# The causal convolution's matmuls on 64x64 quarters of the PE array, with the channels permuted on the host

## What was changed

The diagonal is cut into 64x64 blocks. A matmul now reads 64 partitions, uses a 64x64 block of weights and writes 64 partitions of one bank. For each pair of channel groups and each tap there are four such matmuls, one on each quarter of the array, instead of two on the whole array; each still streams 512 columns. A bank takes its lower and its upper 64 partitions from different groups, so the host permutes blocks of 64 channels in the projection's weights, the convolution's weights and the cache (and back in the output), and the banks come out in the reference's order. TensorE signals once per pair, waits for the Silu of both groups of the pair two before, and the weights are built from `ident2`, two 64x64 identities one above the other.

```diff
+CONV_IN = np.concatenate([np.arange(64 * b, 64 * b + 64) for p in range(6) for b in (4 * p, 4 * p + 3, 4 * p + 1, 4 * p + 2)])
-    diag = sb("diag", [128, 48, 128], BF16)
+    ident2 = sb("ident2", [128, 64], BF16)
+    diag = sb("diag", [128, 48, 64], BF16)
-    pe_conv, ac_conv = ev("pe_conv", 12), ev("ac_conv", 12)
+    pe_conv, ac_conv = ev("pe_conv", 6), ev("ac_conv", 12)
 # TensorE, conv(t)
-            for m in range(12):
-                w.wait_ge(*ac_xbc.at(i, m))
+            for m in range(0, 12, 2):
+                w.wait_ge(*ac_xbc.at(i, m + 1))
                 if m >= 4:
-                    w.wait_ge(*ac_conv.at(i, m - 4))
+                    w.wait_ge(*ac_conv.at(i, m - 3))
                 else:
-                    w.wait_ge(*ac_u.at(i, 4 + m))
+                    w.wait_ge(*ac_u.at(i, 5 + m))
+                lo = bank(m % 4)[:, 0:T].rearrange("p (s l) -> p s l", s=S)
+                hi = bank(m % 4 + 1)[:, 0:T].rearrange("p (s l) -> p s l", s=S)
                 for k in range(4):
-                    if t.p:
-                        ins = mm(bank(m % 4)[:, 0:T], diag[:, k * 12 + m, :], Xv[:, m, 0, k:k + L], k, 4)
-                    else:
-                        ins = mm(bank(m % 4)[:, 0:T].rearrange("p (s l) -> p s l", s=S), diag[:, k * 12 + m, :],
-                                 Xv[:, m, :, k:k + L], k, 4)
+                    j = k * 12 + m
+                    mm(lo[0:64], diag[0:64, j, :], Xv[0:64, m, :, k:k + L], k, 4)
+                    mm(hi[64:128], diag[64:128, j, :], Xv[64:128, m, :, k:k + L], k, 4)
+                    mm(lo[64:128], diag[0:64, j + 1, :], Xv[0:64, m + 1, :, k:k + L], k, 4)
+                    ins = mm(hi[0:64], diag[64:128, j + 1, :], Xv[64:128, m + 1, :, k:k + L], k, 4)
                 ins.then_inc(pe_conv.sem, 1)
 # ScalarE
             for m in range(12):
-                w.wait_ge(*pe_conv.at(i, m))
+                w.wait_ge(*pe_conv.at(i, m // 2))
 # GpSimd, once
+        e.tensor_tensor(out=ident2[:, :], in0=ident_b[:, 0:64], in1=ident_b[:, 64:128], op=ALU.add).then_inc(k_, 1)
         for j in range(48):
-            ins = e.tensor_scalar(out=diag[:, j, :], in0=ident_b[:, :], ...
+            ins = e.tensor_scalar(out=diag[:, j, :], in0=ident2[:, :], ...
 # host
+    w_in[:, 2048:3584] = w_in[:, 2048 + CONV_IN]
```

More of the change, by code:

```diff
@@ L1158, in gpsimd_program @@
                 e.memset(corr[:, g, t_:t_ + 1], float(wd) / float(t_ + 1))
+        e.tensor_tensor(out=ident2[:, :], in0=ident_b[:, 0:64], in1=ident_b[:, 64:128], op=ALU.add).then_inc(k_, 1)
+        w.wait_ge(k_, 6)
         for j in range(48):
-            ins = e.tensor_scalar(out=diag[:, j, :], in0=ident_b[:, :], scalar1=vecs[:, V_CW + j:V_CW + j + 1],
+            ins = e.tensor_scalar(out=diag[:, j, :], in0=ident2[:, :], scalar1=vecs[:, V_CW + j:V_CW + j + 1],
                                   scalar2=None, op0=ALU.mult)
@@ L1169, in halo @@
             elif i > 0:
-                w.wait_ge(*pe_conv.at(0, 11))
+                w.wait_ge(*pe_conv.at(0, 5))
                 w.wait_ge(*dv_pl.at(0, 13))
@@ L1438, in prep_shared @@
     w_ada = f(inp["w_ada"][0])
-    w_in = f(inp["w_in"][0])
+    w_in = f(inp["w_in"][0]).copy()
+    w_in[:, 2048:3584] = w_in[:, 2048 + CONV_IN]
     sh = {}
@@ L1458, in prep_shared @@
     for k in range(4):
-        vecs[:, V_CW + k * 12:V_CW + (k + 1) * 12] = _fm(cw[k], 12)
+        vecs[:, V_CW + k * 12:V_CW + (k + 1) * 12] = _fm(cw[k][CONV_IN], 12)
     vecs[:, V_CB:V_CB + 12] = _fm(inp["conv_b"][0], 12)
@@ L1481, in prep_core @@
     m["cpool"] = np.ascontiguousarray(cp_.reshape(4, 15, 8, 128).transpose(3, 2, 0, 1))
-    cc = f(inp["cache_conv"][0, 4 * c:4 * c + 4])
+    cc = f(inp["cache_conv"][0, 4 * c:4 * c + 4][:, :, CONV_IN])
     m["cconv"] = np.ascontiguousarray(cc.reshape(4, 3, 12, 128).transpose(3, 2, 0, 1))
@@ L1509 @@
     npool_p = cat([r["npool_p"].reshape(2, 128, 8, 15).transpose(0, 3, 2, 1).reshape(2, 15, 1024) for r in rs])[None]
-    nconv_p = cat([r["nconv_p"].reshape(2, 128, 12, 3).transpose(0, 3, 2, 1).reshape(2, 3, 1536) for r in rs])[None]
+    back = np.argsort(CONV_IN)
+    nconv_p = cat([r["nconv_p"].reshape(2, 128, 12, 3).transpose(0, 3, 2, 1).reshape(2, 3, 1536)[:, :, back] for r in rs])[None]
     nssm_p = cat([r["nssm_p"].transpose(0, 2, 1).reshape(2, 16, 64, 128) for r in rs])[None]
     npool_s = cat([r["npool_s"].reshape(128, 8, 4, 15).transpose(2, 3, 1, 0).reshape(4, 15, 1024) for r in rs])[None]
-    nconv_s = cat([r["nconv_s"].reshape(128, 12, 4, 3).transpose(2, 3, 1, 0).reshape(4, 3, 1536) for r in rs])[None]
+    nconv_s = cat([r["nconv_s"].reshape(128, 12, 4, 3).transpose(2, 3, 1, 0).reshape(4, 3, 1536)[:, :, back] for r in rs])[None]
     nssm_s = cat([r["nssm_s"].transpose(0, 2, 1).reshape(4, 16, 64, 128) for r in rs])[None]
```

## The computation

```python
def causal_conv(xbc, hist, conv_w, conv_b):
    L = xbc.shape[1]
    full = jnp.concatenate([hist, xbc], axis=1)
    out = conv_b
    for k in range(SSD_CONV):                      # 4 taps
        out = out + conv_w[k] * full[:, k:k + L]   # one weight per channel and tap
    return jax.nn.silu(out), full[:, -(SSD_CONV - 1):]

proj = h @ w_in
u, z, xbc, dt_raw = jnp.split(proj, [1024, 2048, 3584], axis=-1)
xbc, new_conv = causal_conv(xbc, conv_hist, conv_w, conv_b)
```

## Where the time went without the edit

| | before |
|---|---|
| time, median of 3 | 4163.0 us |
| time of the profiled execution | 4162.86 us |
| span of its slowest core, in the profile | 4161.2 us |
| the eight cores | 4151.5 to 4161.2 us, mean granted clock 0.967 to 0.971 |
| PE busy | 3817.3 us (92%), 20582 matmuls |
| DVE, ACT, POOL busy | 48%, 41%, 27% |
| chain that ended last | PE 81%, DVE 7%, ACT 3% |

### Profiler output for the unedited kernel

The page is one execution under the profiler, slowest core; times in us unless marked ns, Lnnn a source line. Parts: engine busy times, 40 slices in busy tenths (PEclk is TensorE's granted clock), DMA queues, the critical chain, the costliest instruction groups (busy, mean ns, idle before and its releaser), DMA issues.

```text
span 4161.2 us, 58991 instructions; the slowest of 8 cores (4151.5 to 4161.2 us)
## 1 busy us (share of the span) xinstructions
PE 3817.3 (92%) x20582; PEld 1889.1 (45%) x20582; DVE 1990.9 (48%) x2250; ACT 1723.1 (41%) x3097; POOL 1123.9 (27%) x893
## 2 busy tenths in 40 slices
PE   0995199999999999999999999999999999999996
PEld 0962044444444444444444444444444444444444
DVE  0016046364636454555646463645455564646353
ACT  0024045353535353544535353535354453545332
POOL 3004023140405041322314140504132231414131
PEclk9996599999999999999999999999999999999996
DMA  9449944435344444447443544444444444355647
GB/s 143 149 145 112 141 152 151 151 136 180 142 152 161 153 162 148 158 151 163 152 163 133 175 142 156 158 152 161 153 159 145 163 151 158 141 156 140 212 148 251
DMA packets 92444, 647.31 MB, mean 156 GB/s; under 512 B 15776, under 2 KB 17184, under 8 KB 18720
## 3 DMA queue, kind: packets, MB, share of 16 engines
q1 hardware_dynamic: 90576, 614.66, 43.7%
q0 software_dynamic: 1584, 28.87, 6.2%
HBM read 634.92 MB, written 65.75 MB: 168 GB/s over the span
## 4 chain that ended last, share of the span: by engine, by line
PE 81%; DVE 7%; another core or an unknown queue 4%; issue 4%; ACT 3%; DMA 1%; POOL 0%; DVEq 0%; ACTq 0%; POOLq 0%; SPq 0%
PE ps L303 79%; DVE sb_h L857 2%; DVE sb_SR L857 1%; DVE sb_ytm L857 1%; DVE sb_xD L865 1%; ACT sb_xD L626 1%; PE ps L518 1%; DMA sb_ring<-wff_b 1%; PE ps L438 1%; DVE sb_X L865 1%; DVE sb_xD L857 0%; DVE sb_G L857 0%; ACT sb_h L626 0%; ACT sb_SR L626 0%
## 5 line engine op out<-in xcount | busy, mean ns | idle before, releaser
L303 PE MATMUL ps<-sb_h,sb_ring 128*128 128x512 bf16 (+1 forms) x7072 | 1511.0, 371 | 27.6 <-ACT sb_h L626 13.9
L303 PEld LDWEIGHTS ps<-sb_h,sb_ring 128*128 128x128 bf16 x7072 | 664.6, 99 | 786.6 <-issue 37.7
L303 PE MATMUL ps<-sb_G,sb_ring 128*128 128x512 bf16 (+1 forms) x4352 | 937.3, 373 | 8.2 <-DMA sb_ring<-wff_b 6.7
L303 PEld LDWEIGHTS ps<-sb_G,sb_ring 128*128 128x128 bf16 x4352 | 413.4, 100 | 479.7 <-issue 19.4
L626 ACT ACTIVATE sb_h<-sb_X 128x512 bf16<-128x512 f32 (+1 forms) x408 | 245.9, 605 | 867.5 <-DVE sb_X L865 808.7
L303 PE MATMUL ps<-sb_catT,sb_ring 128*128 128x512 bf16 (+1 forms) x2176 | 455.4, 370 | 84.8 <-DMA sb_ring<-wout_b 84.8
L865 DVE SCALAR_TENSOR_TENSOR sb_X<-ps,sb_mod,sb_X 128x512 f32<-128x512 f32 (+1 forms) x320 | 201.8, 644 | 673.8 <-PE ps L303 673.8
L626 ACT ACTIVATE sb_G<-ps,sb_vecs 128x512 bf16<-128x512 f32 (+1 forms) x544 | 361.0, 664 | 377.5 <-PE ps L303 372.4
L1275 POOL TENSOR_TENSOR sb_G<-sb_G 128x512 bf16<-128x512 bf16 (+1 forms) x272 | 290.1, 1068 | 409.3 <-ACT sb_G L626 409.3
L303 PEld LDWEIGHTS ps<-sb_catT,sb_ring 128*128 128x128 bf16 x2176 | 205.3, 98 | 330.1 <-issue 90.9
L1230 POOL TENSOR_TENSOR sb_xdtd<-sb_xdt,sb_eall 128x1024 bf16<-128x1024 bf16 (+1 forms) x68 | 130.3, 1916 | 654.9 <-DVE sb_xdt L857 654.9
(11 more groups left out here) (112 smaller groups left out, 3507.8 us busy)
## 6 DMA issues: line engine op xcount, KB each, us to landing
sb_ring<-wff_b SPq DMA_DIRECT2D x272, 1024.0 KB, 5.0
sb_ring<-win_b SPq DMA_DIRECT2D x119, 1024.0 KB, 5.8
sb_ring<-wout_b SPq DMA_DIRECT2D x68, 1024.0 KB, 5.8
sb_X<-xp SPq DMA_DIRECT2D x64, 1024.0 KB, 9.4
y_p<-sb_X SPq DMA_DIRECT2D x32, 1024.0 KB, 10.8
sb_G<-w_ada_r SPq DMA_DIRECT2D x12, 2048.0 KB, 9.1
wff_b<-w_ff_r POOLq DMA_DIRECT2D x16, 1024.0 KB, 90.4
win_b<-w_in_r POOLq DMA_DIRECT2D x7, 1024.0 KB, 44.5
```

The source lines that it names most:

```text
L303: return e.matmul(out, lhsT=lhsT, rhs=rhs, start=(k == 0), stop=(k == n - 1))
```

## Expected

TensorE paces the convolution, but after the change ScalarE's table load and Silu would bound it: 2.1 us per tile over 16 tiles gives 4130 us, bare weight loads 4142. Between them it chose 4133, range 4112 to 4175 with 8 chances in 10.

## Measured

About level: a run takes 0.26% less time than it did.

The changed kernel takes 4150.99 us (median) against 4163.77 us for the kernel before, measured beside it: a ratio of 0.9974, 95% interval 0.9961 to 0.9986. That is 12.8 us less, where 30 were forecast. The profiled execution took 4150.44 us, the span of its slowest core is 4148.8 us (8 cores: 4142.8 to 4148.8), and the mean granted clock of the cores went from 0.967-0.971 to 0.962-0.967. (Executions in which one die ran disturbed are left out of every comparison here.)

What follows compares the result with a forecast made beforehand.

Steps and rivals of the forecast that it cites:

- Do the quarters run at once?: Prompt convolution on TensorE: four quarter matmuls run together, a pair of groups takes 0.88 us instead of 1.76, 84 us saved.
- weight loads that do not hide: Convolution rounds on TensorE: four bare weight loads of 30 ns each would make a round 0.34 us, a pair 1.36.
- the quarters run in turn: Rival: quarters one after another at 0.22 us each, 21.1 us a tile, 4332 us; slower by over 2% had 0.12.
- two at a time: Rival: row halves side by side, column halves in turn; TensorE takes what it took, 4163 to 4185 us; no chance given.
- Does ScalarE take over as the limit?: Convolution: ScalarE cannot follow TensorE, with Silu at 0.62 us each, 1.25 per pair, after a table load of 1.28 us.
- ScalarE alone as the limit: Case for the convolution: gate projection starts near 1038.2 instead of 1040.25, 2.1 us earlier per tile, about 33 us, 4130 us.
- weight loads bare: Case for the convolution: four unhidden weight loads per round leave a gain of about 1.3 us per tile, 21 us, 4142 us.
- a choice between them: Likeliest case for the kernel, put between the Silu-limited 4130 us and the bare-load 4142 us: 4133 us.
- 1.9 us per tile times 16 tiles: Whole kernel: the convolution's gain per tile counted in full over 16 prompt tiles, giving 4133 us.
- within 2%: Whole kernel: time within 2% of the kernel before, chance 0.85.

## Looking back

### Why the prediction missed: the wait was named, its price was not

Forecast were 4133 us, 30 less than the kernel before (4163 us); measured were 4151.0 against 4163.8, 12.8 less. The main cause is that ScalarE, which empties the four PSUM banks, holds the faster matmuls up: TensorE's saving turns into a new wait of 1.89 us per tile. The forecast had the direct price of that about right (1.9 us left to gain per tile, 1.82 measured). It put at nothing what the wait does to TensorE's clock and what the rest of the kernel does with a shorter stage, and there about 17 of 29 us went.

- **Do the quarters run at once? Right.** Twice as many matmuls of 512 columns take 106.0 us of TensorE instead of 169.0; a round of four on the four quarters takes about 1.89/8 = 0.236 us (eight rounds, up to the first of the matmuls put behind them in the run that fills the wait: 1025.79 to 1027.68), where one on the whole array takes 10.40/48 = 0.217. The forecast allowed up to 0.34 for weight loads that do not hide; a round is only 0.02 longer. The rivals that the quarters run in turn (4332 us) or two at a time (4163 to 4185) did not come true. The Trainium skill, page "TensorEngine Tiling (Array Packing)", Key Properties, says that different tiles can load weights and multiply in parallel; this case's trace agrees, with those 0.236 us.

- **Does ScalarE take over as the limit? Right, and it is the main reason why so little of TensorE's saving arrives.** The stage went from 10.40 to 8.58 us per tile, not to the 24 x 0.236 = 5.7 of its rounds. TensorE fills four banks in 1.9 us, and then waits 1.89 us for a Silu table load of 1.28 us and two Silu. With that table loaded a few us earlier, by a Silu of two elements that nothing reads, and nothing else changed, the wait is 0.62 us, the stage 7.31 us, and the kernel 4129.6 us, against 4167.3 for the kernel before on the same chip. The forecast was 2.1 us per tile with ScalarE alone as the limit, 1.3 with weight loads bare, and 1.9 as a choice between them; 1.82 was measured. That the choice came so near is in part luck, since weight loads took next to nothing. The Trainium skill, page "TensorEngine Tiling (Array Packing)", PSUM Bottleneck, says that tiling speeds up TensorE but not the taking out of PSUM; this case's trace agrees, with 35.9 us of new waits for ScalarE.

- **The step that failed: 1.9 us per tile times 16 tiles, with nothing else changed.** 16 x 1.82 = 29.1 us were there to be had, and about 12 of them arrived. The sums of the stages give the rest:
  - *The wait costs more than its length.* Behind 1.89 us of idle TensorE the granted clock falls to its lower level in 2 to 5 of a core's 16 prompt tiles, and the stage takes 9.5 us instead of 8.6, about 4 us per core. Shown: with the wait filled by seven matmuls that do nothing useful, none of the 128 prompt tiles of the eight cores took the longer form.
  - *Longer MLP stages.* In both kernels TensorE waits 2.23 us for VectorE in the scan and MLP, and behind that wait the clock falls in some tiles, at 1.7 us each. The median core went from 5 such stages to 8.5, and its scan and MLP got 4.9 us longer. With the wait in the convolution filled there were 6 or 7; with the kernel before, one tap left out so that its convolution is as short (8.66 us), 6 to 8; with the Silu table loaded early, 1 to 5. The count moved with each of these, with a wait in the convolution or without. So at most a part is that wait's; what sets the count, and why a given tile is hit, stays open.
  - *The first tile cannot gain.* Its output projection waits for weights on their way in by DMA (82.65 us before, 83.07 after), and the second tile's projection starts at 533 to 540 us in both kernels. What its convolution saves is lost, and the output projections are 3.3 us longer in sum. Those starts differ by 7 us among the cores of one run, so how much of the 3.3 is the change's is not shown.
  - *Small terms.* The convolution starts 0.1 us later behind the last projection in each tile (+1.6 us in sum). The sample tile, which runs at the lower clock, lost 3.4 us on the median core: its convolution went from 4.6 to 6.7 us and its gate projection from 14.9 to 16.0. All eight cores pause at one place in that convolution, for 0.2 to 3.2 us (1.57 on the slowest), and no record explains it. It is not the quarters' pace: in the run that fills the prompt tiles' wait, the sample tile's program is the same, the pause there is gone, and its convolution takes 4.68 us.

  29.1 - 4 - 4.9 - 3.3 - 1.6 - 3.4 = 11.9 us, against 12.8 measured. Of these losses only the 4 us of the clock in the convolution are shown by an experiment; the others are read from the stages.

- **The range** of 4112 to 4175 us held the time, and within 2% was right; but 30 us were forecast and 12.8 came. The part to doubt was that a stage's saving may be multiplied by the tiles as if every other stage stood still.

### What to carry to other kernels

Before an engine that sets the pace is made faster, lay its new pace beside the one that empties its buffers, with what stands ahead of the first of these, such as a table load: here the faster matmuls alone gave 12.8 us, and with that load out of the way the same matmuls gave 37.7 (4167.3 to 4129.6 us, on another chip, where the kernel before was run too). And where a change turns work of TensorE into waiting, price the clock too: behind a wait of 1.9 us TensorE came back at the lower clock, half the upper, in 2 to 5 of 16 tiles. A stage that is shorter and still busy, and a stage that is shorter by as much but has a wait in it, are not worth the same.

### What the runs showed of the hardware that was not expected

- Four 64x64 matmuls on the four quarters, issued with the row halves in turn and each with its own weight load, take 0.236 us per round, within 9% of one 128x128 matmul of the same 512 columns (0.217 us).
- Behind a wait of TensorE of 1.89 us the granted clock fell to its lower level (1.2 of 2.4 GHz), but not each time: in 2 to 5 of a core's 16 prompt tiles. With the wait filled down to 0.28 us no prompt tile of 128 showed it.
- Seven matmuls whose result nobody reads cost the stage nothing (8.58 us with and without them where the clock stayed up), since they stood in a wait, and kept the clock from falling.
